# A hybrid decoder layer on eight cores: the order of weights, memory products and norm rows in the first group

## The diff under test

The weights' transfers of group 0 begin once input tile 0 has landed (before: tile 1), and in the order f, q, i, mq, cb, ca, hgt, wmk, wmv (before: f, q, i, cb, ca, mq, wmk, wmv, hgt). In group 0 TensorE computes all of f, then all of q, then i, mq, cb and ca, m0's transposes, hgt with m1's transposes in its midst, and then the memory products (keys by token, keys transposed, values by token). The norm rows for the input and for the memory, before spread to 128 partitions by a broadcast transfer, are loaded as one row, multiplied by a column of ones on TensorE and copied by ScalarE. The memory tiles' input buffers become those of tiles 0 and 1, so their loads wait for these tiles' normalisation, and the loads of tiles 4 and 5 for the memory tiles'. Two of VectorE's four convolution diagonals are built after its decay scans. The waits for the stores of the memory keys and values move to the first convolution's copy and to the second group's start.

```diff
 # TensorE
+def spread_row(i, n):
+    pe.wait_ge(*grow_in[i].at(n))
+    for hf in range(2):
+        ins = pe.matmul(bank((1, 5)[i] + hf), lhsT=ones32[0:1, :], rhs=grow[i][0:1, 512 * hf:512 * hf + 512], start=True, stop=True)
+    ins.then_inc(*tr_done.up("gain", n))
...
+spread_row(0, 0)
...
 if G.gi == 0:
     pe.wait_ge(*w1_in["f"].at(3))
-    pe.wait_ge(*w1_in["q"].at(3))
-for h in range(4):
-    ... f of h, q of h ...
-if G.gi == 0:
-    norm_T("m0")
-    norm_T("m1")
+    for h in range(4):
+        decays(h)
+    pe.wait_ge(*w1_in["q"].at(3))
+    for h in range(4):
+        queries(h)
+    spread_row(1, 4)
     pe.wait_ge(*w1_in["i"].at(3))
...
 if G.gi == 0:
+    pe.wait_ge(*w1_in["mq"].at(3))
+    memory_queries()
+    pe.wait_ge(*w1_in["cb"].at(3))
     pe.wait_ge(*w1_in["ca"].at(3))
-    pe.wait_ge(*w1_in["cb"].at(3))
...
 if G.gi == 0:
-    memory_kv()
+    norm_T("m0")
     pe.wait_ge(*w1_in["hgt"].at(3))
 for tt in range(len(G.tiles)):
     ...
+    if G.gi == 0 and tt == 1:
+        norm_T("m1")
+if G.gi == 0:
+    memory_kv()
 # VectorE
-for j in range(4):
-    ... diagonal j ...
-norm_h("m0", gMem)
+diagonal(0)
+diagonal(1)
...
 decay(2)
 if Pv:
     ln_center(Pv)
-else:
-    norm_h("m1", gMem)
 decay(3)
+if not Pv:
+    diagonal(2)
+    diagonal(3)
+    dve.wait_ge(*setup_act.at("gain", 4))
+    norm_h("m0", gMem)
...
 gated(3)
+if not Pv:
+    norm_h("m1", gMem)
 # GpSimd
-pool.wait_ge(*x_in[1].at(1))
+pool.wait_ge(*x_in[0].at(0))
+weights(W("f"), w1["f"], w1_in["f"])
 pool.wait_ge(*setup_pool.at("one"))
-weights(W("f"), w1["f"], w1_in["f"])
 root(0, 1.0 / 1024, EPS)
 root(1, 1.0 / 1024, EPS)
 weights(W("q"), w1["q"], w1_in["q"])
...
 weights(W("i"), w1["i"], w1_in["i"])
+weights(W("mq"), w1["mq"], w1_in["mq"])
 weights(W("cb"), w1["cb"], w1_in["cb"])
 weights(W("ca"), w1["ca"], w1_in["ca"])
-weights(W("mq"), w1["mq"], w1_in["mq"])
-weights(wmk, wkv[0], wkv_in, 0)
-weights(wmv, wkv[1], wkv_in, 1)
 weights(W("hgt"), w1["hgt"], w1_in["hgt"])
+weights(wmk, wkv[0], wkv_in[0])
+weights(wmv, wkv[1], wkv_in[1])
 # SyncE
 x_load(0)
-sp.dma_start(out=gA[:], in_=gains[0:1, :].partition_broadcast(128)).then_inc(*gain_in.up(0))
-for n in (1, 2, 3, "m0", "m1"):
-    x_load(n)
+sp.dma_start(out=grow[0][0:1, :], in_=gains[0:1, :]).then_inc(*grow_in[0].up(0))
...
+x_load(1)
...
+x_load(2)
+x_load(3)
+sp.dma_start(out=grow[1][0:1, :], in_=gains[4:5, :]).then_inc(*grow_in[1].up(4))
+x_load("m0")
+x_load("m1")
...
-gain(gMem, 4)
-x_load(4)
-x_load(5)
...
 store_hT(GROUPS[0])
+x_load(4)
+x_load(5)
```

More of the change, by code:

```diff
@@ L245, in xt @@
         def xt(i):
-            return rf((180, 184, 108, 112, 149, 153)[i] * KB, 1024)
+            return rf((180, 184, 108, 112)[i] * KB, 1024)
         hb = rb(188 * KB, 1024)
@@ L251, in build_program @@
         vec36f = rf(165 * KB, 512)
+        grow = [rf(167 * KB, 1024), rf(171 * KB, 1024)]
         Vs = [rb(56 * KB, 8, 512), rb(116 * KB, 8, 512)]
@@ L265, in kvp @@
         def kvp(i):
-            return rf((173, 175, 177, 85)[i] * KB, 512)
+            return rf((165, 73, 167, 75)[i] * KB, 512)
         def w2off(d):
@@ L333, in build_program @@
         gain_in = counter("gain_in", 16)
-        wkv_in = counter("wkv_in", 16)
+        grow_in = [counter("grow_in%d" % i, 16) for i in range(2)]
+        wkv_in = [counter("wkv_in%d" % e, 16) for e in range(2)]
         w1_in = {nm: counter("w1_" + nm, 16) for nm in W1}
         bf_done = {nm: counter("bf_" + nm, 16) for nm in ("mix", "cache", "ffn")}
-        x_in = [counter("x_in%d" % i, 16) for i in range(6)]
+        x_in = [counter("x_in%d" % i, 16) for i in range(4)]
         kv_out = counter("kv_out", 16)
@@ L444, in build_program @@
         mx4, rs4 = stat[:, 40:44], stat[:, 44:48]
-        x_slot = {2: 2, 3: 3, "m0": 4, "m1": 5}
+        x_slot = {2: 2, 3: 3, "m0": 0, "m1": 1}
         for t_ in (0, 1) + tuple(range(4, 17)):
@@ L496, in tensor_program, with token_rows @@
             held[0] = setup_act.at("vec")
+            def spread_row(i, n):
[3 more added lines that the diff above has]
+                ins.then_inc(*tr_done.up("gain", n))
+                for hf in range(2):
+                    held[(1, 5)[i] + hf] = setup_act.at("gain", n)
+            pe.wait_ge(*setup_dve.at("ones"))
+            spread_row(0, 0)
             def memory_kv():
-                pe.wait_ge(*wkv_in.at(1, 3))
+                pe.wait_ge(*wkv_in[0].at(3))
                 pe.wait_ge(*hT_ready.at("m1"))
-                for mt in range(2):
-                    for e, wv in ((0, wmk), (1, wmv)):
-                        b = (4, 5, 6, 3)[2 * mt + e]
+                def token_rows(e, wv):
+                    for mt in range(2):
+                        b = 4 + mt
                         take(b)
@@ L507, in memory_kv @@
                         held[b] = mem_ready.at("kv", mt, e)
+                token_rows(0, wmk)
                 for m in range(2):
-                    take(4 + m)
+                    b = (6, 3)[m]
+                    take(b)
                     for h in (2 * m, 2 * m + 1):
-                        ins = mm(bank(4 + m)[:, 256 * (h % 2):256 * (h % 2) + 256], [(wmk[:, k, 128 * h:128 * h + 128], memT[:, k, :]) for k in range(8)])
+                        ins = mm(bank(b)[:, 256 * (h % 2):256 * (h % 2) + 256], [(wmk[:, k, 128 * h:128 * h + 128], memT[:, k, :]) for k in range(8)])
                     ins.then_inc(*proj_done.up("kT", m))
-                    held[4 + m] = mem_ready.at("kT", m)
+                    held[b] = mem_ready.at("kT", m)
+                pe.wait_ge(*wkv_in[1].at(3))
+                token_rows(1, wmv)
             for n in GROUPS[0].tiles:
@@ L535, in tok, with decays @@
                     return [(hT[:, k, 128 * tt:128 * tt + 128], W(nm)[:, k, :]) for k in range(8)]
-                if G.gi == 0:
-                    pe.wait_ge(*w1_in["f"].at(3))
-                    pe.wait_ge(*w1_in["q"].at(3))
-                for h in range(4):
+                def decays(h):
                     b = next_bank()
@@ L543, in stage_proj, with queries @@
                     held[b] = act_step.at(G.name, "thf", h)
+                def queries(h):
                     b = next_bank()
@@ L546, in stage_proj, with memory_queries @@
                     held[b] = q_ready.at(G.name, h)
-                if G.gi == 0:
-                    norm_T("m0")
-                else:
+                def memory_queries():
+                    for h in range(4):
+                        b = next_bank()
+                        mm(bank(b)[:, 0:Wg], feat("mq", h)).then_inc(*proj_done.up(G.name, "mq", h))
+                        held[b] = mq_ready.at(G.name, h)
+                if G.gi == 0:
+                    pe.wait_ge(*w1_in["f"].at(3))
+                    for h in range(4):
+                        decays(h)
+                    pe.wait_ge(*w1_in["q"].at(3))
+                    for h in range(4):
+                        queries(h)
+                    spread_row(1, 4)
+                    pe.wait_ge(*w1_in["i"].at(3))
+                else:
+                    for h in range(4):
+                        decays(h)
+                        queries(h)
                     ln_sums(GROUPS[G.gi - 1])
-                if G.gi == 0:
-                    norm_T("m1")
-                    pe.wait_ge(*w1_in["i"].at(3))
                 for tt in range(len(G.tiles)):
@@ L637, in att_score @@
                     pe.wait_ge(*mq_ready.at(G.name, 3))
+                    if G.gi == 0 and u == 0:
+                        pe.wait_ge(*mem_ready.at("kT", 1))
                     take(7)
@@ L655, in att_av @@
                     e2 = u % 2
+                    if G.gi == 0 and u == 0:
+                        pe.wait_ge(*vb_ready.at(1))
                     pe.wait_ge(*pT_ready.at(G.name, u))
@@ L903, in norm_sq @@
                 act.wait_ge(*x_in[x_slot[n]].at(n))
-                if nst_of[n] < 24:
+                if n in ("m0", "m1") or nst_of[n] < 24:
                     act.wait_ge(*tr_done.at("h", before(n)))
@@ L907, in norm_sq @@
                     act.wait_ge(*ss_ready.at(before(n)))
-                sum_sq(n, xt(x_slot[n]), hb if nst_of[n] < 24 else junk0)
+                sum_sq(n, xt(x_slot[n]), hb if n in ("m0", "m1") or nst_of[n] < 24 else junk0)
             def norm_evac(n, dst):
@@ L915, in group_evac, with gain_rows @@
                 norm_evac(G.tiles[tt], hTv(G)[:, :, 128 * tt:128 * tt + 128])
+            def gain_rows(i, n, dst):
+                act.wait_ge(*tr_done.at("gain", n))
+                for hf in range(2):
+                    ins = act.copy(dst[:, 512 * hf:512 * hf + 512], bank((1, 5)[i] + hf))
+                ins.then_inc(*setup_act.up("gain", n))
             norm_sq(0)
+            gain_rows(0, 0, gA[:])
             norm_sq(1)
@@ L924, in scalar_program @@
             group_evac(GROUPS[0], 1)
-            norm_sq("m0")
             group_evac(GROUPS[0], 2)
-            norm_sq("m1")
```

(109 more changed lines are left out.)

## The program it belongs to

```python
def _memory_kv(mem, mem_norm_g, w_mem_kv):       # mem: 256 memory tokens per prompt
    m = _rmsnorm(mem, mem_norm_g)
    k, v = jnp.split(jnp.einsum('bmd,de->bme', m, w_mem_kv), 2, axis=-1)
    return k, v                                   # both are outputs, too
...
h = _rmsnorm(x, norm_pre_mix)
z = jnp.einsum('bld,de->ble', h, w_in)
ca, cb, hq, hf, hi, hgate, mq, gl = jnp.split(z, idx, axis=-1)
u = ca * sigmoid(cb)                 # branch A: causal depthwise convolution of u, width 31
logf = log(lb + (1 - lb) * sigmoid(hf)); k = (1 - lb) * sigmoid(-hf)
q, v = silu(hq), hi                  # branch B: gated linear recurrence, then * silu(hgate)
# branch C: cross-attention of mq into the memory keys and values
out = (g0 * conv(u) + g1 * hgrn(q, k, v, logf) + g2 * attention(mq, mem_k, mem_v)) @ w_out
```

## Where the time went without the edit

| | before |
|---|---|
| time, median of 3 (lowest to highest) | 1435.05 us (1430.71 to 1438.78) |
| the profiled execution, slowest of its 8 cores | 1438.1 us (its span) |
| spans of the 8 cores in that execution | 1415.8 to 1438.1 us |
| TensorE busy | 1254.9 us, 87% of the span |
| VectorE / ScalarE / GpSimd busy | 662.6 / 511.7 / 249.1 us |
| chain that ended last: TensorE / transfers / VectorE | 70% / 9% / 7% |
| TensorE busy within the first 110 us | 69.05 us |

### Profiler output for the unedited kernel

One profiled execution on the slowest core, in us unless ns is written; L12 is line 12 of the kernel. 1 busy time (PEld: TensorE's weight loads), 2 busy tenths in 40 slices (PEclk: granted clock), 3 DMA queues, 4 the chain that ended last, 5 costly groups with the idle time before them and its releaser, 6 DMA issues.

```text
span 1438.1 us, 23474 instructions; the slowest of 8 cores (1415.8 to 1438.1 us)
## 1 busy us (share of the span) xinstructions
PE 1254.9 (87%) x8220; PEld 629.6 (44%) x8220; DVE 662.6 (46%) x1017; ACT 511.7 (36%) x1087; POOL 249.1 (17%) x373
## 2 busy tenths in 40 slices
PE   1797987897987634999998998799999999999997
PEld 0344434444445433444443444444444444444455
DVE  5736866877966445345545555431221122132122
ACT  3337647657556453223323333331111111111111
POOL 5404414424424123001111101100000000000000
PEclk9899989999998755899999999999999999999999
DMA  9984974947837999925565131695020030030020
GB/s 203 180 146 76 145 118 81 162 97 124 158 77 110 159 286 308 357 70 153 114 133 160 58 104 49 209 344 200 30 88 1 18 130 0 1 117 30 1 96 31
DMA packets 47518, 176.96 MB, mean 123 GB/s; under 512 B 12251, under 2 KB 13275, under 8 KB 37405
## 3 DMA queue, kind: packets, MB, share of 16 engines
q0 software_dynamic: 11520, 55.06, 25.6%
q1 hardware_dynamic: 35885, 120.42, 24.9%
HBM read 182.86 MB, written 77.20 MB: 181 GB/s over the span
## 4 chain that ended last, share of the span: by engine, by line
PE 70%; DMA 9%; DVE 7%; issue 6%; ACT 5%; POOL 2%; DVEq 0%; SPq 0%; ACTq 0%; POOLq 0%
PE Q L477 55%; PE Q L873 11%; DMA br_d<-arena 3%; PE Q L603 2%; DMA h_d<-arena 1%; DMA arena<-w1q 1%; DMA arena<-b_kt 1%; ACT arena L1062 1%; DMA o_nhs<-arena 1%; ACT arena L900 1%; DMA x_d<-arena 1%; DMA arena<-x_all 1%; DVE arena L1345 1%; DVE arena L1436 1%; DVE arena L1457 1%
## 5 line engine op out<-in xcount | busy, mean ns | idle before, releaser
L477 PE MATMUL Q<-arena 128*128 128x512 bf16 (+3 forms) x5096 | 946.6, 347 | 95.3 <-DMA arena<-w1q 10.6
L477 PEld LDWEIGHTS Q<-arena 128*128 128x128 bf16 x5096 | 460.7, 101 | 576.9 <-issue 142.8
L1618 DVE TENSOR_TENSOR arena<-arena,Q 128x512 bf16<-128x512 f32 (+1 forms) x110 | 66.8, 608 | 262.6 <-PE Q L477 260.6
L1629 POOL TENSOR_SCALAR stat<-stat 128x1 f32<-128x1 f32 x70 | 19.0, 271 | 829.1 <-ACT arena L900 828.0
L873 PE MATMUL Q<-arena 128*128 128x512 bf16 x748 | 162.3, 379 | 0.0
L1247 ACT ACTIVATE arena<-Q 128x512 f32<-128x512 f32 (+1 forms) x110 | 58.7, 533 | 282.8 <-PE Q L477 278.7
L1205 ACT ACTIVATE arena<-Q 128x512 f32<-128x512 f32 (+1 forms) x120 | 63.3, 533 | 172.6 <-PE Q L477 160.6
L1571 DVE SCALAR_TENSOR_TENSOR arena<-arena,Q 128x512 f32<-128x512 f32 (+1 forms) x120 | 71.0, 605 | 91.7 <-PE Q L477 73.0
L873 PEld LDWEIGHTS Q<-arena 128*128 128x128 bf16 x748 | 73.2, 98 | 88.0
L900 ACT ACTIVATE arena<-Q 128x1024 bf16<-128x1024 f32 x34 | 34.8, 1023 | 161.6 <-PE Q L873 118.9
L1600 DVE SCALAR_TENSOR_TENSOR arena<-Q,stat,gA 128x1024 f32<-128x1024 f32 x17 | 21.8, 1283 | 111.1 <-POOL stat L1631 111.1
(11 more groups left out here) (174 smaller groups left out, 1082.0 us busy)
## 6 DMA issues: line engine op xcount, KB each, us to landing
b_late<-w_late POOLq DMA_DIRECT2D x27, 1024.0 KB, 16.0
arena<-x_all SPq DMA_DIRECT2D x34, 512.0 KB, 5.0
arena<-b_late SPq DMA_DIRECT2D x10, 1024.0 KB, 12.5
arena<-b_late SPq DMA_DIRECT2D x8, 1152.0 KB, 19.1
x_d<-arena SPq DMA_DIRECT2D x17, 512.0 KB, 5.8
arena<-x_d SPq DMA_DIRECT2D x17, 512.0 KB, 3.3
y<-arena SPq DMA_DIRECT2D x17, 512.0 KB, 2.6
arena<-b_late SPq DMA_DIRECT2D x13, 512.0 KB, 17.6
```

What stands on the lines that cost most here:

```text
L477: ins = pe.matmul(out, lhsT=a, rhs=b, start=(start and i == 0), stop=(stop and i == n - 1))
L1618: dve.tensor_tensor(act3(j)[:, 0:G.W], sg3(j % 2)[:, 0:G.W], bank(2 * (j % 2) + 1)[:, 0:G.W], op=ALU.mult).then_inc(*act_ready.up(G.name, j))
```

## Expected

TensorE was taken as the limit, starting late and stopping once: 11 us won at the start, the 8.68 us stop mostly gone, about 3 us returned, so 16 to 17 us earlier; predicted 1418 us, range 1408 to 1430.

## Timing with the edit

The kernel needs nearly the same time, 0.46% less.

| | before | with the change |
|---|---|---|
| median of 21 runs each, side by side | 1439.11 us | 1430.82 us |
| ratio, 95% interval | 1 | 0.9954 (0.9937 to 0.9971) |
| spans of the 8 cores, profiled execution | 1415.8 to 1438.1 us | 1414.4 to 1428.0 us |

The medians include runs in which one or both dies ran at a lowered clock; the ratios leave these out. The kernel is faster by 0.46%, about 6.6 us of 1435. That is the forecast direction, at two fifths of the forecast size, and 1430.82 us lies just above the range.

The account below looks back on a forecast made before the run.

Parts of the forecast that it names:

- The start was put at 26 us: First group's projections: products begin at 26 us, once the fourth tile is transposed and copied, not at 36.93; 11 us won.
- The old stop: TensorE's 8.68 us wait, until 61.64 us, for the memory tile's normalisation behind three head scans; forecast to mostly go.
- about 3 us return: First group's stage: about 3 us lost again to weights arriving about as fast as used and a short second-memory-tile wait.
- about 8 us earlier: Weights queued on tile 0, which ScalarE has at 5.22 us, not after tile 1, issued at 13.48: about 8 us earlier.
- 65 us: Rest of TensorE's work in the first group's stage, said to stay: 15.58 + 47.61 plus transposes, 65 us.
- the 94 forecast for the change: End of the first group's projection stage: near 94 us instead of 110, 16 to 17 us earlier.
- The other side: Strongest contrary case: early weights slow tiles 1 to 3, late values' matrix stalls TensorE before attention, memory-store waits add; 1438 us.

## Looking back

### Why the prediction was wrong

**What held.** The kernel was forecast to become faster because TensorE starts its products earlier in the first group's stage, and because this stage lies on the path to the end. The start was put at 26 us; it is at 26.33 us in the mean of the eight cores, 10.2 us earlier than before. The old stop of 7.4 to 8.7 us for the memory tiles is gone. And what the stage wins reaches the end: behind it the cores take 1316.0 us in the mean, 1317.3 before, and the kernel with the store moved, the second memory tile early and the late diagonals behind the gated products, whose stage ends 9.9 us earlier still, has a mean span 10.0 us shorter.

**The step that failed: "about 3 us return", for weights that arrive as fast as they are used and a short wait for the second memory tile.** 10.4 us return. That is the main cause of the small gain: the old stops, 9.1 us in all, are replaced by new ones that are longer in sum, so that the stage gains its earlier start less 1.3 us of stops and 3.7 us of additional work, and ends 5.2 us earlier (105.05 us, not 110.22) instead of 16. Of the 11 us by which the stage ends later than forecast, 7.4 are these stops and 3.3 additional work.

- The stop for weights is 5.1 us in the mean before cb and ca (another 1.1 us stood before mq). The transfers were read as full, and rightly. But that the weights come "about 8 us earlier" held for the first matrix (issued at 5.6 us in the mean, 12.4 before) and not for the next two: GpSimd still waits for tile 1 before it issues q's transfers, at 17.1 us in the mean and 17.4 before, and i's follow at 22.1 and 22.4. And the matrix mq was put ahead of cb and ca. So ca's weights landed at an estimated 64.6 us (the issue of the last transfer plus the longest time to landing; 63.8 before), while TensorE, with its earlier start and its old stop gone, wanted cb and ca, both at once, at 59.7 us. The issue itself was not late: ca's four transfers were issued from 28.05 us on the slowest core, and the products began at 64.36.
- Three runs bear on that stop. With a 1 MB store taken out from among the weights, cb and ca began 2.25 us earlier. In the kernel with the store moved, the second memory tile early and the diagonals later, a core whose weights came in time passed through cb and ca in 13.97 us, while another waited 5.92 us and then took 16.71 us. With the first product held until q's weights were there as well, TensorE began 6.3 us later, but reached the attention only 1.9 us later: within the stage most of the early start was waited away. The kernel's time did not follow that: it was 0.9991 (0.9965 to 1.0018) of the kernel before, 0.37% above the 0.9954 of the change, as if most of the early start had been worth its time (the intervals overlap a little), and why is open.
- The stop for the second memory tile is 4.17 us on every core. The forecast called it short, without the chain: its squares stood behind the copy of the first tile's transposes, and its norm ran beside GpSimd's work on two tiles of 128 x 512, in 4.06 us instead of 1.28. With that tile's normalisation moved up behind the first one's, and no other edit, the stop went and the attention began 5.4 us earlier; the ratio to the kernel before was 0.9928 (0.9899 to 0.9958), 0.9954 (0.9937 to 0.9971) with the change as it is. These intervals overlap, so it is the stage that shows the gain.

**A term that was mis-sized: "65 us" for the rest of the work.** It is 68.3 us in the mean. 1.9 us are the spread of the memory norm row, two products in f32, left out of the sum although the diff shows them; the other 1.8 fit a second slow start of the clock, as there are two stops now and not one: the 80 products behind the second stop took 15.30 to 15.98 us, and 14.02 in the kernel without that stop. The forecast had the low clock after the old stop in view, but did not charge it to the new ones. So the stop of 4.17 us cost 6.2 us in the stage: from the first cb product to the attention it took 40.20 us with the stop and 34.01 without.

With the measured sizes the sum closes: 26.3 + 68.3 + 10.4 = 105.0 us. And with the store moved, the second memory tile early and the late diagonals behind the gated products, the stage ended at 95.13 us, near the 94 forecast for the change, and the ratio was 0.9884 (0.9863 to 0.9904). So a gain of the forecast size was there to be had; the change as written left most of it in two stops.

**The other side, as named:** tiles 1 to 3 slowed by early weights, and the values' matrix coming so late that TensorE waits before the attention. Neither occurred: the fourth tile was transposed by 24.9 us in the mean of the cores, 25.2 before, and no product waited for a memory matrix. The late matrix was ca.

What stays open: how early ca's weights could land. Their landing varies by 5 us between cores of one execution, and moving one store explains only a part of the stop. Neither q's transfers issued ahead of the wait for tile 1 nor mq put back behind cb and ca was run, and as the transfers were full (a share of 1.00 to 1.09 in the stretches from 12 to 63 us on core 3), it is not shown that either would help.

### What to carry to other kernels

When a start is moved forward, walk on through the same stage with a second clock, the transfers': for each later matrix, set the time at which it is now wanted beside the time at which it lands, and see whether its own issue moved at all: here the first matrix was issued 6.8 us earlier, and the next two 0.3. A gain at the head is worth only as much as the next wait lets through. And where a stop moves, follow the chain of its new place engine by engine, and charge it with the low clock after it and not its idle time alone.

### What was not expected of the hardware

- A stop of 4 to 6 us put the granted clock of TensorE to 0.50 to 0.62 over the next 4 us: 10 or 12 products instead of 18 or 19. 64 products took 13.97 to 13.99 us with no stop ahead of them or one below 1 us, and 15.45 to 16.80 us behind the stops for ca of 3.86 to 6.95 us with the change alone. The Trainium skill, page "TensorE: Matmul & The Clock Gate", section "Part 1: The HAM clock gate", names 1.2 GHz as the rate of an idle array and 2.4 GHz as that of a busy one; the 0.50 and 1.00 of these rows agree.
- A product of one row of 128 ones with 512 f32 values appears as two matmuls of about half a us each; the two that spread a norm row took 1.98 us, as long as nine bf16 products of 128 x 512 at full clock (0.22 us each).
- Beside two GpSimd products on tiles of 128 x 512, a VectorE norm of a 128 x 1024 tile took 4.06 us, elsewhere in the changed kernel 1.28 to 1.32 us.
